# Delta rule in a hybrid block: beta folded into the decay exponent, the value term added by TensorE, the state's decay applied by GpSimd

## The diff under test

N (the strictly lower matrix of the triangular system) was a product of three factors for each head: the keys' products, beta, and the decay. For the 14 tiles that are not the core's own, ln(beta) is now added to the exponent's bias, and N is one product of two over all heads. The term beta*v is no longer added on VectorE into r; TensorE adds Z times it into the accumulation of vnew, by four more matmuls. The state's decay factor is multiplied in by GpSimd into a new tile, `kept`, ahead of time, and VectorE only adds. ln(beta) is computed once in the first stage, by one step more on VectorE and by Exp and Ln on ScalarE in place of a reciprocal.

```diff
@@ first stage, gates
+                    gs.do(nc.vector.scalar_tensor_tensor(out=gln[:, :, :], in0=raw_beta, scalar=-1.0, in1=raw_beta, op0=ALU.mult, op1=ALU.min))
...
-                    gs.do(nc.vector.tensor_scalar(beta[:, :, :], beta[:, :, :], 1.0, None, ALU.add))
-                    gs.do(nc.vector.reciprocal(beta[:, :, :], beta[:, :, :]))
+                    gs.do(nc.vector.scalar_tensor_tensor(out=gln[:, :, :], in0=sm[:, :, R_B:R_B + H], scalar=0.0, in1=gln[:, :, :],
+                                                        op0=ALU.min, op1=ALU.subtract))
...
+                    gs.do(nc.vector.tensor_tensor(gln[:, :, :], gln[:, :, :], gcum[:, :, :], ALU.add))
...
-                    ga.do(nc.scalar.activation(beta[:, :, :], sm[:, :, R_B:R_B + H], ACT.Exp, scale=-1.0))
-                    act.wait_ge(gate_dve, 2)
+                    act.wait_ge(gate_dve, 3)
+                    ga.do(nc.scalar.activation(gln[:, :, :], gln[:, :, :], ACT.Exp))
...
+                    ga.do(nc.scalar.activation(gln[:, :, :], gln[:, :, :], ACT.Ln, bias=one_col[:, :]))
...
+                    ga.do(nc.scalar.activation(beta[:, :, :], gln[:, :, :], ACT.Exp))
@@ GpSimd
+            def decay(t):
+
+                if t:
+                    waits(pool, t - 1, TAIL)[1]("S")
+                else:
+                    pool.wait_ge(const_set, 7)
+                nc.gpsimd.tensor_tensor(B("kept"), B("state"), col(egl, t), ALU.mult).then_inc(decayed, 1)
...
+                if s == "a3" and t + 1 < NT:
+                    decay(t + 1)
@@ TensorE
                     dv("r")
                     waits(eng, t, MID)[1]("Z3")
-                    step(heads("vnew", T("Z", t), B("r")))
+                    f_ac("vb")
+                    step(heads("vnew", T("Z", t), T("vb", t), (T("Z", t), B("r"))))
@@ ScalarE
-                        last = nc.scalar.activation(T("X", t)[:, h, :], T("X", t)[:, h, :], ACT.Exp, scale=-1.0, bias=gcum[:, t, h:h + 1])
+                        last = nc.scalar.activation(T("X", t)[:, h, :], T("X", t)[:, h, :], ACT.Exp, scale=-1.0,
+                                                    bias=(gcum if is_own(t) else gln)[:, t, h:h + 1])
@@ VectorE
-                    for h in range(H):
+                    for h in range(H if is_own(t) else 0):
                         last = nc.vector.scalar_tensor_tensor(out=T("N", t)[:, h, :], in0=bank("kk")[:, h, :], scalar=beta[:, t, h:h + 1],
                                                               in1=T("X", t)[:, h, :], op0=ALU.mult, op1=ALU.mult)
+                    if not is_own(t):
+                        last = nc.vector.tensor_tensor(T("N", t), bank("kk"), T("X", t), ALU.mult)
...
-                    f_ac("vb")
-
-                    for h in range(H):
-                        last = nc.vector.scalar_tensor_tensor(out=single["r"][:, h, :], in0=bank("kS")[:, h, :], scalar=nbeg[:, t, h:h + 1],
-                                                              in1=T("vb", t)[:, h, :], op0=ALU.mult, op1=ALU.add)
-                    step(last)
+                    step(nc.vector.tensor_tensor(B("r"), bank("kS"), col(nbeg, t), ALU.mult))
...
-                    for h in range(H):
-                        last = nc.vector.scalar_tensor_tensor(out=single["state"][:, h, :], in0=single["state"][:, h, :],
-                                                              scalar=egl[:, t, h:h + 1], in1=bank("state")[:, h, :],
-                                                              op0=ALU.mult, op1=ALU.add)
-                    step(last)
+                    dve.wait_ge(decayed, t + 1)
+                    step(nc.vector.tensor_tensor(B("state"), B("kept"), bank("state"), ALU.add))
```

More of the change, by code:

```diff
@@ L214, in projection_and_scores @@
         ident, triu, score = [early[n] for n in "ident triu score".split()]
-        gcum, beta, nbeg, etail, egl = [early[n] for n in "gcum beta nbeg etail egl".split()]
+        gcum, beta, nbeg, etail, egl, gln = [early[n] for n in "gcum beta nbeg etail egl gln".split()]
         zeros = score[:, 1, 0:B_HEADS * P]
@@ L353, in side @@
                     else:
-                        sp.wait_ge(gate_act, 7)
+                        sp.wait_ge(gate_act, 9)
                         sp.dma_start(blocks[3].rearrange("t (h p) -> (t h) p", p=P), gates_T[:, :]).then_inc(gates_out, 16)
@@ L496, in gates @@
                                                         op0=ALU.mult, op1=ALU.min))
+                    raw_beta = sm[:, :, R_B:R_B + H]
+                    gs.do(nc.vector.scalar_tensor_tensor(out=gln[:, :, :], in0=raw_beta, scalar=-1.0, in1=raw_beta, op0=ALU.mult, op1=ALU.min))
                 elif k == 1:
-                    dve.wait_ge(gate_act, 4)
+                    dve.wait_ge(gate_act, 5)
                     gs.do(nc.vector.scalar_tensor_tensor(out=sp_a[:, :, :], in0=sp_a[:, :, :], scalar=0.0, in1=sp_b[:, :, :],
@@ L502, in gates @@
                                                         in1=alog[:, :].unsqueeze(1).to_broadcast([P, NT, H]), op0=ALU.mult, op1=ALU.mult))
-                    gs.do(nc.vector.tensor_scalar(beta[:, :, :], beta[:, :, :], 1.0, None, ALU.add))
-                    gs.do(nc.vector.reciprocal(beta[:, :, :], beta[:, :, :]))
+                    gs.do(nc.vector.scalar_tensor_tensor(out=gln[:, :, :], in0=sm[:, :, R_B:R_B + H], scalar=0.0, in1=gln[:, :, :],
+                                                        op0=ALU.min, op1=ALU.subtract))
                 elif k == 2:
-                    dve.wait_ge(gate_act, 6)
+                    dve.wait_ge(gate_act, 8)
                     gs.do(nc.vector.tensor_tensor(etail[:, :, :], glast[:, :, :], gcum[:, :, :], ALU.subtract))
+                    gs.do(nc.vector.tensor_tensor(gln[:, :, :], gln[:, :, :], gcum[:, :, :], ALU.add))
                 else:
-                    dve.wait_ge(gate_act, 8)
+                    dve.wait_ge(gate_act, 10)
                     gs.do(nc.vector.scalar_tensor_tensor(out=nbeg[:, :, :], in0=beta[:, :, :], scalar=-1.0, in1=egc[:, :, :],
@@ L811, in side @@
                     elif what == "gates" and n == 0:
-                        pe.wait_ge(gate_dve, 4)
+                        pe.wait_ge(gate_dve, 5)
                         pe.wait_ge(v_low, NB)
@@ L816, in side @@
                     elif what == "gates":
-                        pe.wait_ge(gate_act, 6)
+                        pe.wait_ge(gate_act, 7)
                         nc.tensor.transpose(side_bank[0:NT * H, 2 * NT * H:2 * NT * H + P], flat(gcum), ident[:, :]).then_inc(gate_pe, 1)
@@ L825, in side @@
                             pe.wait_ge(v_low, NB)
-                            pe.wait_ge(gate_act, 7)
+                            pe.wait_ge(gate_act, 9)
                             pe.wait_ge(lowered, len(index.units))
@@ L958, in deltanet_and_selection @@
         gg, ln_qk = sb("gg", [P, 1]), sb("ln_qk", [P, 1])
-        gcum, beta, nbeg, etail, egl = [kept[n] for n in "gcum beta nbeg etail egl".split()]
+        gcum, beta, nbeg, etail, egl, gln = [kept[n] for n in "gcum beta nbeg etail egl gln".split()]
         rot, table = sb("rot", [P, 2, 2, 1024]), sb("table", [P, 2, 2, 1024])
@@ L975, in deltanet_and_selection @@
         sq = rn = sb("sq", [P, 2, H, P])
-        single = {n: sb(n, [P, H, P]) for n in "E F E2 F2 r vnew state".split()}
+        single = {n: sb(n, [P, H, P]) for n in "E F E2 F2 r vnew state kept".split()}
         single |= {n: spare[:, k, :].rearrange("p (h s) -> p h s", h=H) for k, n in enumerate(("osq", "oz"))}
@@ L999, in deltanet_and_selection @@
         rot_in, table_in = [[sem(f"{n}{u}") for u in range(2)] for n in ("rot_in", "table_in")]
-        by_cos, by_sin, rotated, rounded, lowered = map(sem, "by_cos by_sin rotated rounded lowered".split())
+        by_cos, by_sin, rotated, rounded, lowered, decayed = map(sem, "by_cos by_sin rotated rounded lowered decayed".split())
         aq_out, begun, probed, selected, sel_s, trial_set = map(sem, "aq_out begun probed selected sel_s trial_set".split())
@@ L1186, in _ @@
             distances(0)
+            decay(0)
             run_rounds(steps, extra)
@@ L2014, in program @@
         early = {n: ctx.enter_context(nc.sbuf_tensor("e_" + n, [P, P], fp32)) for n in "ident triu upper_far off16".split()}
-        early |= {n: ctx.enter_context(nc.sbuf_tensor("e_" + n, [P, S // P, B_HEADS], fp32)) for n in "gcum beta nbeg etail egl".split()}
+        early |= {n: ctx.enter_context(nc.sbuf_tensor("e_" + n, [P, S // P, B_HEADS], fp32)) for n in "gcum beta nbeg etail egl gln".split()}
         early["front"] = ctx.enter_context(nc.sbuf_tensor("e_front", [P, 6 * B_HEADS * P], fp32))
```

## What the kernel has to compute

```python
def gated_delta_rule_chunked(q, k, v, g, beta):
    ...
    gc = jnp.cumsum(g, axis=-1)
    decay = jnp.exp(jnp.where(incl, gc[..., :, None] - gc[..., None, :], -jnp.inf))
    kb = k * beta[..., None]
    m = jnp.where(strict, jnp.einsum('bhncd,bhnsd->bhncs', kb, k) * decay, 0.0)
    a = m + jnp.eye(CHUNK, dtype=m.dtype)
    rhs = jnp.concatenate([v * beta[..., None], kb * jnp.exp(gc)[..., None]], axis=-1)
    sol = lax.linalg.triangular_solve(a, rhs, left_side=True, lower=True, unit_diagonal=True)
    u, w = sol[..., :dv], sol[..., dv:]
    att = jnp.einsum('bhncd,bhnsd->bhncs', q, k) * decay
    ...
    def step(state, inp):
        u_n, w_n, qd_n, att_n, kt_n, gl_n = inp
        v_new = u_n - jnp.einsum('bhcd,bhde->bhce', w_n, state)
        o_n = jnp.einsum('bhcd,bhde->bhce', qd_n, state) + jnp.einsum('bhcs,bhse->bhce', att_n, v_new)
        state = state * gl_n[..., None, None] + jnp.einsum('bhcd,bhce->bhde', kt_n, v_new)
        return state, o_n
```

## The kernel as it stood

| | before |
|---|---|
| time, median of 3 runs | 1135.67 us (1133.8 to 1142.7) |
| profiled execution: time, span of the slowest core | 1134.93 us, 1133.1 us |
| spans of the 8 cores | 1114.9 to 1133.1 us |
| busy over the span: TensorE, VectorE, ScalarE, GpSimd | 83%, 62%, 57%, 40% |
| busy in 565 to 588 us (23 us): TensorE, VectorE, ScalarE, GpSimd | 18.51, 18.50, 19.78, 14.08 us |
| busy in 680 to 703 us (23 us): TensorE, VectorE, ScalarE, GpSimd | 18.78, 10.50, 12.44, 11.69 us |
| GpSimd's wait for its first step of the solve (a DMA), 460 to 780 us | 73.4 us in 13 waits |

### One profiled run, no edit

The page is one execution under the profiler, slowest core; times in us unless marked ns, Lnnn a source line. Parts: engine busy times, 40 slices in busy tenths (PEclk is TensorE's granted clock), DMA queues, the critical chain, the costliest instruction groups (busy, mean ns, idle before and its releaser), DMA issues. The chain is left out here.

```text
span 1133.1 us, 17126 instructions; the slowest of 8 cores (1114.9 to 1133.1 us)
## 1 busy us (share of the span) xinstructions
PE 943.9 (83%) x5917; PEld 817.3 (72%) x5917; DVE 698.3 (62%) x1265; ACT 649.0 (57%) x1202; POOL 458.0 (40%) x645
## 2 busy tenths in 40 slices
PE   4979899999999746577878778665888889999996
PEld 3757678888888625566767667663666789999996
DVE  4667455657554585888886644644888545555543
ACT  5444346767666466688887445223766545455442
POOL 2220437567554346665655564300100033344440
PEclk9889989999999957998999989996999999999999
DMA  6727656563444346865524331205100144555551
GB/s 192 225 90 198 205 169 183 172 212 113 144 145 142 102 91 116 223 162 137 144 72 108 94 85 32 53 1 204 39 1 2 60 145 163 174 177 178 199 191 38
DMA packets 121445, 146.71 MB, mean 129 GB/s; under 512 B 32560, under 2 KB 86416, under 8 KB 120592
## 3 DMA queue, kind: packets, MB, share of 16 engines
q1 hardware_dynamic: 115024, 135.66, 42.0%
q10 hardware_dynamic: 6336, 9.96, 2.5%
HBM read 123.02 MB, written 22.58 MB: 128 GB/s over the span
## 5 line engine op out<-in xcount | busy, mean ns | idle before, releaser
L288 POOL TENSOR_TENSOR wl<-e_front,wh 128x1024 fp32r<-128x1024 f32 x53 | 129.7, 2448 | 204.8 <-ACT wh L605 204.6
L769 PE MATMUL ps<-xh,wh 128*128 128x512 f32 (+1 forms) x480 | 180.7, 377 | 18.8 <-DVE xl L303 13.2
L1635 POOL TENSOR_TENSOR m_wl<-m_raw,m_wh 128x1024 fp32r<-128x1024 f32 x38 | 91.9, 2418 | 247.7 <-ACT m_wh L1792 247.7
L771 PE MATMUL ps<-xh,wl 128*128 128x512 f32 (+1 forms) x480 | 176.7, 368 | 0.0
L770 PE MATMUL ps<-xl,wh 128*128 128x512 f32 (+1 forms) x480 | 176.7, 368 | 0.0
L769 PEld LDWEIGHTS ps<-xh,wh 128*128 128x128 f32 x480 | 92.9, 194 | 40.4 <-issue 16.6
L479 DVE SCALAR_TENSOR_TENSOR conv_out<-ps,cw,conv_out 128x511 f32<-128x511 f32 (+3 forms) x108 | 77.5, 718 | 69.7 <-ACT conv_out L625 67.0
L770 PEld LDWEIGHTS ps<-xl,wh 128*128 128x128 f32 x480 | 93.1, 194 | 14.3 <-issue 0.5
L771 PEld LDWEIGHTS ps<-xh,wl 128*128 128x128 f32 x480 | 92.7, 193 | 14.8
L1732 PE MATMUL m_ps<-m_ah,m_wh 128*128 128x256 f32 x320 | 93.9, 293 | 3.9 <-DVE m_al L1971 2.9
L1792 ACT ACTIVATE m_wh<-m_raw 128x1024 fp32r<-128x1024 f32 x72 | 75.6, 1050 | 35.0 <-DMA m_raw<-w_units 35.0
(11 more groups left out here) (256 smaller groups left out, 2406.3 us busy)
## 6 DMA issues: line engine op xcount, KB each, us to landing
m_raw<-w_units SPq DMA_DIRECT2D x72, 512.0 KB, 3.9
e_front<-w_proj SPq DMA_DIRECT2D x54, 512.0 KB, 4.5
x_raw<-xT SPq DMA_DIRECT2D x32, 512.0 KB, 6.9
projT<-conv_out ACTq DMA_DIRECT2D x32, 256.0 KB, 3.9
e_front<-projT SPq DMA_DIRECT2D x32, 256.0 KB, 5.7
e_front<-gates_dram SPq DMA_DIRECT2D x16, 256.0 KB, 5.2
n_dram<-g_N SPq DMA_DIRECT2D x16, 256.0 KB, 2.4
g_Dinv<-dinv_dram SPq DMA_DIRECT2D x16, 256.0 KB, 3.0
```

The costliest lines, as they stand in the source:

```text
L288: engine.tensor_tensor(wl[:, n % WR], w_raw[:, n % RAW], wh[:, n % WR].bitcast(fp32), ALU.subtract).then_inc(done, 1)
L769: nc.tensor.matmul(acc, high[:, k, :], part(xh), start=(k == 0), stop=False)
L771: last = nc.tensor.matmul(acc, low[:, k, :], part(xh), start=False, stop=(k == KC - 1))
L1635: engine.tensor_tensor(wl[:, n % RING, :], raw[:, n % RAW, :], wh[:, n % RING, :].bitcast(fp32), ALU.subtract).then_inc(done, 1)
```

## A guess before measuring

ScalarE and VectorE were taken as nearly full in search rounds, TensorE and inter-engine latencies as bounding later ones. About +4 us and -2 us gave about +2 us on 1135.67: 1137 us predicted, range 1127 to 1145 us.

## On the chip

Slower: a run takes 0.54% more time than it did.

The changed kernel takes 1140.99 us (median of 20 runs) against 1136.03 us for the kernel before, also in 20 runs. The ratio is 1.0054, 95% interval 1.0029 to 1.0079, so about +6 us, with 3 to 9 in the interval.

A forecast was written before the change was run, and what follows sets the result against it.

The forecast's parts named there:

- The passes cost 0.9 us each round: TensorE, vnew: eight added passes stand behind the wait for r, don't overlap it, and take an estimated 0.9 us more.
- r's saving of 0.44 us counts in the loaded rounds: Loop through r and vnew, rounds with ScalarE probes: gains 0.9, loses r's 0.44; +0.45 us in some 8 rounds, about +4 us.
- The savings on N and on the state lie on a shorter branch in the loaded rounds: VectorE, rounds with ScalarE probes: 0.44 us each saved on N and state lies off the loop that bounds the round.
- The forecast of -0.4 to 0 us for such a round: Rounds without ScalarE probes: both branches count, 0.9 less 0.44 for r, 0.44 for N and part of the state's 0.44.
- The other eight rounds give back 2 us: The 8 or so rounds without ScalarE probes: -0.4 to 0 us each, -2 us together.
- GpSimd is free: GpSimd's one 128x512 product, 1.27 us, is needed only a round later and GpSimd waits for DMA each round: no cost.

## Review

### Why the prediction held, and where its sum was off

The prediction was 1137 us, a loss of some 2 us that doesn't matter; the kernel got 0.54% slower (0.29 to 0.79%), 1140.99 us against 1136.03 us. The direction held, and so did the main mechanism, passes that stand behind a wait. Two steps failed: that r's shorter time counts in the loaded rounds, and that GpSimd's product is free. The main cause of the loss is the value term on TensorE, eight passes put into vnew behind the wait for r: this part alone, in the kernel before, made it 0.75% slower (0.49 to 1.01%), and the changed kernel without it took 1.0008 times the time before (0.9984 to 1.0033).

- *The passes cost 0.9 us each round.* About right at the full clock: from vnew to the next group, E, it was 1.44 us before and 2.22 us after in the loaded rounds (those with probes on ScalarE), +0.78 us. They cost by their place: eight passes of the same shape, unused, ahead of TensorE's wait for N, left the kernel without the value term on TensorE at 1.0010 (0.9980 to 1.0040), where it was 1.0008.
- *r's saving of 0.44 us counts in the loaded rounds.* This step failed. r did fall from 1.12 to 0.68 us, but vnew started 1.17 us after r's start before and 1.16 us after, because TensorE was busy with the front's sums of squares (two passes of 512 columns, ahead of vnew in its order) for about 0.94 us and started vnew when it had issued them. In rounds 14 to 16, which have no front and so no such sums, the same interval fell from 1.17 to 0.73 us. The prediction saw that wait as one for r alone; before the change, r and the sums ended at about the same time (vnew started 0.06 us behind r's end), so a shorter r had nothing to give. With the saving at nought a loaded round should lose about 0.8 us and not 0.45; in rounds 5 to 8 the mean over 8 cores grew by 0.85 to 1.12 us. This growth is not the passes' alone: with the value term back on VectorE these rounds still grew by 0.44 to 0.95 us.
- *The savings on N and on the state lie on a shorter branch in the loaded rounds.* Held as far as the rows show. N's transpose came 0.44 us earlier (1.18 to 0.74 us), and the stretch from it to the next r grew by 0.90 us. The timeline of a loaded round of the changed kernel shows what ends there:

```profile
578.54 0.68 DVE L1518 TENSOR_TENSOR g_N<-g_ps,g_X 128x512 f32<-128x512 f32 x1
...
579.28 0.66 PE L1219 MATMUL g_ps<-e_ident,g_N 128*128 128x128 f32 x4 [1.60 <-DVE g_N L1518]
...
579.86 1.89 ACT L1325 ACTIVATE g_act_junk<-e_score,g_trial 128x1920 int8<-128x1920 f32 x1
...
583.06 0.57 ACT L1360 ACTIVATE g_E<-g_ps 128x512 f32<-128x512 f32 x1
...
583.68 2.07 PE L1212 MATMUL g_ps<-g_Z,g_E 128*128 128x128 f32 x8 [1.13 <-ACT g_E L1360]
```

TensorE takes N's transpose early, and then waits 1.13 us for ScalarE's copy of E, which stands in ScalarE's order behind a probe of 1.89 us. In three rounds without ScalarE's probes, rounds 9 to 11, the savings did count beside the passes: 0.44 us on N and 0.30 us from the state to N, against 0.78 us for the passes, and the round took 18.40 us instead of 18.28 us; with the value term on TensorE alone, which saves neither, it took 19.13 us. The forecast of -0.4 to 0 us for such a round was nearly met, in part by luck: r's 0.44 us, which it counted, was missing here too (1.17 and 1.16 us from r to vnew), and the smaller passes (0.78 for 0.9 us) and the state's 0.30 us made up for most of it.

- *The other eight rounds give back 2 us.* This term was mis-sized for the last ones. It counted N's saving in all of them, but the fronts of rounds 12 and 13 are the core's own tiles, which keep the old N (1.18 us from N to its transpose, before and after), and rounds 14 to 16 have no front. And in rounds 13 to 16 the passes cost more: from vnew to E it was 1.87 us before and 3.58 us after. TensorE stands still for over 3 us ahead of vnew in these rounds, and soon behind that its clock is at the lower level. Timeline of such a round, first of the kernel before:

```profile
720.32 1.21 PE L1196 MATMUL g_ps<-g_r,g_Z 128*128 128x128 f32 x8 [3.56 <-DVE g_r L1523]
...
721.31 1.92 PE L1196 MATMUL g_ps<-g_Dinv,g_LT 128*128 128x128 f32 x8
...
723.03 1.86 PE L1196 MATMUL g_ps<-g_LT,g_Dinv 128*128 128x128 f32 x8
```

and of the changed kernel:

```profile
733.57 0.49 PE L1212 MATMUL g_ps<-g_vb,g_Z 128*128 128x128 f32 x2 [3.27 <-DVE g_r L1540]
...
734.15 0.64 PE L1212 MATMUL g_ps<-g_vb,g_Z 128*128 128x128 f32 x2
...
736.29 0.63 PE L1214 MATMUL g_ps<-g_r,g_Z 128*128 128x128 f32 x2
...
736.72 1.43 PE L1212 MATMUL g_ps<-g_Dinv,g_LT 128*128 128x128 f32 x8
...
737.98 1.06 PE L1212 MATMUL g_ps<-g_LT,g_Dinv 128*128 128x128 f32 x8
```

Busy us of each engine, granted clock, DMA share and GB/s in the slow stretch, of the kernel before and then of the changed one (there with the half us ahead of it):

```profile
721.30:724.70 3.40, 3.40 (x18) 3.40 (x17) 0.00 (x0) 1.19 (x2) 2.62 (x11) 0.50 0.02 5
```

```profile
733.60:734.10 0.50, 0.50 (x4) 0.50 (x5) 0.00 (x0) 0.00 (x0) 0.38 (x2) 0.97 0.00 0
734.10:736.70 2.60, 2.60 (x14) 2.60 (x13) 0.00 (x0) 0.00 (x0) 2.05 (x8) 0.50 0.00 0
```

A granted clock of 0.50 is 1.2 GHz, half of the full 2.4 GHz. Before, it fell on the two groups of E and F (1.92 and 1.86 us); now it falls on vnew's passes, and the two groups behind them take 1.43 and 1.06 us. So the passes cost 1.71 us and 0.75 us of it comes back from E to the state (4.14 to 3.39 us); here r's shorter time does count. From the 13th r to the 16th the three kernels with the passes took 62.2 to 63.2 us (mean of cores), the kernel before and the two without the passes in vnew 60.5 to 61.2 us. The Trainium skill, "TensorE: Matmul & The Clock Gate", section "What's actually happening", has the throttled clock as the default that activity releases. The rows agree in that the clock was 0.50 soon behind an idle stretch of 3.27 us; the first half us behind it still had 0.97.

- *GpSimd is free.* This step failed in one part. Nothing waits for its product: VectorE's idle time ahead of the state (64.3 us) was all for TensorE. But while GpSimd computes it, some of VectorE's instructions do not end: an update of one column, 0.16 us by itself, took 2.09 us and ended with GpSimd's products. The 24 updates and the 5 sums of 1024 columns that this hits took 23.9 us of VectorE in rounds 1 to 8, against 16.1 us before the change and 18.0 us in the changed kernel without GpSimd's product. What it costs in the total stays open: with the state back on VectorE the kernel took 1.0035 times the time before (1.0007 to 1.0062), not told apart from 1.0054.

So most of VectorE's saving was lost on VectorE itself. Three times 0.44 us a round are 10.6 us in rounds 1 to 8, but its busy time from the first r to the ninth fell only from 139.9 to 138.0 us (mean of cores), for it spent 7.8 us more in the updates and sums that GpSimd's product delays. N as one product and GpSimd's decay, without the value term on TensorE, left the time where it was (1.0008). Whether N as one product gains anything alone is not shown: no run has it without GpSimd's product and without the passes. The saving on the instructions fits a fixed cost of each: four of 128 columns took 1.12 us, one of 512 columns 0.69 us. The Trainium skill, "VectorE: DVE Perf Modes", section "The TRN2 errata", says that such a cost is paid for each instruction and gives (N+151)/0.96 ns for an fp32 sum of two tensors, which is 691 ns for 512 columns; the trace agrees with 687 ns for the state's sum, which has one operand in PSUM.

Adding the value term ahead of r, in a PSUM bank of its own, was not tried; the unused passes show only that TensorE has room for such work ahead of N.

### What to carry to other kernels

Before work goes from one engine to another, look at what the receiving engine does just before and just behind the place: eight passes behind a wait cost their full 0.78 us, the same eight inside a wait cost nothing measurable. A producer that gets shorter helps only if its consumer stands idle for it at that moment; check the start of the consumer against the end of its previous work as well as against the end of the producer. And where the in-order engines close a round through another engine (here ScalarE's probes), a shorter VectorE can only lengthen a wait elsewhere. Work given to an engine that is idle enough is not free for that: look in the trace of before at what its instructions do to those of other engines that run beside them. There, GpSimd's product of 1.25 us already held up a VectorE step of 0.16 us for 1.11 us.

### What was not expected of the hardware

Work added right behind a long idle stretch of TensorE cost about double here (1.71 us instead of 0.78 us for eight passes) and took over the slow stretch from its followers: vnew's pairs of passes came 0.43 us apart at a granted clock of 0.50, against 0.22 us in the loaded round, and the groups behind them got faster (1.92 and 1.86 us before, 1.43 and 1.06 us after). VectorE's update of one column, 0.16 us by itself, lasted until GpSimd's 128x512 products were done (2.09 us), while VectorE's own count over 2048 columns took 2.34 us in every kernel. GpSimd's product with a broadcast column as second operand took 1.03 us, less than the 1.27 us that it took for a product of two full 128x512 tiles.
